# A two-layer mixer and feed-forward model: the dense feed-forward as seven half-token products for eight

## The diff under test

The dense feed-forward is cut into 17 units: 11 of gate and up (two hidden tiles of each) and 6 of down (four output tiles, over 8, 8 and 6 hidden tiles). A unit has two sides. In each side the weights are a 2 x 2 block matrix and the tokens are cut into two halves of 144; seven products of 3 or 4 matmuls of 144 columns take the place of eight (Winograd's form of Strassen's method). There are 924 matmuls of 144 columns. VectorE makes four sums of weight blocks for each side (up to 512 columns each) one unit ahead, and four sums of token halves for each of the four moving operands. ScalarE copies the partial sums in PSUM to SBUF at four points of the chain, and VectorE adds three further partial sums to them. The two halves of a gate-up unit are multiplied, or a down unit is added to X, in operations of two tiles. The loops are unrolled. The first unit's weights are loaded, and summed, during the mixer's output product.

```diff
+HALF = T // 2
+CHUNKS = ((0, 8), (8, 16), (16, 2 * FT))
+STEPS = ((0, 1), (1, 1), (0, 2), (0, 6), (1, 2), (1, 6), (0, 5), (0, 7), (1, 5), (1, 7), (0, 4), (0, 3), (1, 4), (1, 3))
+STEP_AT = {step: n + 1 for n, step in enumerate(STEPS)}
+SUM_STEPS = ((0, 1), (1, 1), (0, 3), (0, 2), (1, 2), (1, 3), (0, 4), (1, 4))
+SUM_AT = {step: n + 1 for n, step in enumerate(SUM_STEPS)}
+DENSE = ([("gu", i) for i in range(5)] + [("down", (0, c)) for c in range(2)] + [("gu", i) for i in range(5, FT)] +
+         [("down", (c, i)) for c in (1, 2) for i in range(2)])
+ND = len(DENSE)
+FIRST_SLOT = [0 if u % 3 == 0 else 2 * (u % 3) for u in range(ND)]
+FIRST_SLOT[-2:] = [2, 0]
...
-        hid = at(7000, FT, T)
-        sil = at(10200, 3, T)
+        HID = [at(9642, 8, T), at(4158, 8, T)]
+        HIDT = [at(0, 4, 4, HALF), at(11946, 4, 4, HALF)]
+        XT = at(6462, 4, 4, HALF)
+        WSUM = [[at(14250 + 2 * SLOT * i + SLOT * side, 4, SLOT // 4) for side in range(2)] for i in range(2)]
...
+        def dense_bank(side, product):
+            return {1: 0, 6: 0, 7: 0, 4: 0, 2: 2, 5: 4, 3: 4}[product] + side
...
+                    sp.wait_ge(*rw_y(l))
+                    dense_load(0)
...
-                    with sp.Fori(0, NDENSE) as e:
-                        inner = turns.loop(e, FT + KT)
-                        for f in range(FT):
-                            load(inner, a["gu"][bass.ds(e * FT + f, 1)].rearrange("a p n -> p (a n)"), SLOT)
-                        for d in range(KT):
-                            load(inner, a["down"][bass.ds(e * KT + d, 1)].rearrange("a p n -> p (a n)"), FT * P)
-                    turns.after(NDENSE, FT + KT, 1)
+                    for u in range(1, ND):
+                        dense_load(u)
...
             def feed_forward():
-                with pe.Fori(0, NDENSE) as e:
-                    inner = turns.loop(e, FT + KT)
-                    for f in range(FT):
-                        s = slab(inner)
-                        pe.wait_ge(h_done.sem, e * FT + (f + (2 if f < 2 else 1)))
-                        for w in range(2):
-                            for k in range(KT):
-                                if f == 0 and w == 0:
-                                    pe.wait_ge(*nm_xn(1, k + 1))
-                                w0 = P * (KT * w + k)
-                                last = mm(ps[:, 2 * (f % 3) + w, 0:T], ring[:, s, w0:w0 + P], xn[:, k, :],
-                                          start=(k == 0), stop=(k == KT - 1))
-                            last.then_inc((slot_fr[s] if w else g_done).sem, 1)
-                    for d in range(KT):
-                        s = slab(inner)
-                        pe.wait_ge(y_done.sem, e * KT + (d + 1))
-                        for f in range(FT):
-                            if d == 0:
-                                pe.wait_ge(h_done.sem, e * FT + (CREDIT_H + f + 1))
-                            last = mm(ps[:, 6 + d % 2, 0:T], ring[:, s, P * f:P * f + P], hid[:, f, :],
-                                      start=(f == 0), stop=(f == FT - 1))
-                        last.then_inc(slot_fr[s].sem, 1)
-                turns.after(NDENSE, FT + KT, 1)
+                tok = 0
+                for u, (kind, which) in enumerate(DENSE):
+                    first_of = kind == "gu" and which == 0 or kind == "down" and which[1] == 0
+                    for side, product in STEPS:
+                        a11, a12, a21, a22 = dense_blocks(u, side)
+                        whole, sums = moving(u)
+                        n, low, high = pairs_of(u), slice(0, HALF), slice(HALF, T)
+                        if product == 1:
+                            if u > 0:
+                                pe.wait_ge(*part_copied(u - 1, side, 4))
+                            for m in range(2):
+                                if kind == "gu" or m == side:
+                                    pe.wait_ge(*dense_loaded(u, m))
+                            if kind == "down" and first_of and side == 0:
+                                pe.wait_ge(d_end.sem, ENDED[1 + max(v for v in range(u) if DENSE[v][0] == "gu" and
+                                                                    hidden_chunk(DENSE[v][1]) == which[0])])
+                        if product == 2 and u > 0:
+                            pe.wait_ge(*part_added(u - 1, side, 0))
+                        if product == 5 and u > 0:
+                            pe.wait_ge(*part_added(u - 1, side, 2))
+                        if product in (6, 7, 4):
+                            pe.wait_ge(*part_copied(u, side, {6: 1, 7: 2, 4: 3}[product]))
+                        if product in (6, 5, 7, 3):
+                            pe.wait_ge(*weights_summed(u, side, {6: 2, 5: 1, 7: 3, 3: 4}[product]))
+                        if first_of and side == 0 and product in (6, 7, 4):
+                            pe.wait_ge(*tokens_summed(tok, {6: 2, 7: 3, 4: 4}[product]))
+                        if product == 3:
+                            pe.wait_ge(*part_added(u, side, 1))
+                        for k in range(n):
+                            if u == 0 and side == 0 and product in (1, 2):
+                                pe.wait_ge(*nm_xn(1, k + 1 + (n if product == 2 else 0)))
+                            c = slice(P * k, P * k + P)
+                            left, right = {
+                                1: (a11[:, c], whole[:, k, low]),
+                                2: (a12[:, c], whole[:, n + k, low]),
+                                3: (weight_sum(u, side, 4)[:, c], whole[:, n + k, high]),
+                                4: (a22[:, c], sums[:, 3, k, :]),
+                                5: (weight_sum(u, side, 1)[:, c], sums[:, 0, k, :]),
+                                6: (weight_sum(u, side, 2)[:, c], sums[:, 1, k, :]),
+                                7: (weight_sum(u, side, 3)[:, c], sums[:, 2, k, :]),
+                            }[product]
+                            last = mm(ps[:, dense_bank(side, product), 0:HALF], left, right,
+                                      start=(k == 0 and product in (1, 2, 5)), stop=(k == n - 1), skip_group_check=True)
+                        last.then_inc(d_prod.sem, 1)
+                    tok += first_of
+                pe.wait_ge(*part_copied(ND - 1, 1, 4))
+                pe.wait_ge(*part_added(ND - 1, 1, 2))
...
             def feed_forward():
-                with act.Fori(0, NDENSE) as e:
-                    for f in range(FT):
-                        act.wait_ge(g_done.sem, e * FT + (f + 1))
-                        A(sil[:, f % 3, :], ps[:, 2 * (f % 3), 0:T], ACT.Silu).then_inc(s_done.sem, 1)
-                turns.after(NDENSE, FT + KT, 1)
+                for u, (kind, _) in enumerate(DENSE):
+                    rows_ = [part_rows(u, side) for side in range(2)]
+                    def copy(side, n):
+                        act.wait_ge(*product_done(u, side, (1, 6, 7, 4)[n - 1]))
+                        to = (rows_[side][:, 0, 0:HALF], rows_[side][:, 0, HALF:T], rows_[side][:, 1, HALF:T],
+                              rows_[side][:, 1, 0:HALF])[n - 1]
+                        A(to, ps[:, dense_bank(side, 1), 0:HALF], ACT.Silu if n == 4 and side == 0 and kind == "gu" else ACT.Copy)\
+                            .then_inc(d_copy.sem, 1)
+                    if u >= 2:
+                        act.wait_ge(d_end.sem, ENDED[u - 1])
+                    for n in (1, 2, 3):
+                        for side in range(2):
+                            copy(side, n)
+                    copy(0, 4)
+                    if kind == "gu":
+                        act.wait_ge(*part_added(u, 0, 1))
+                        A(rows_[0][:, 1, HALF:T], rows_[0][:, 1, HALF:T], ACT.Silu)
+                        act.wait_ge(*part_added(u, 0, 2))
+                        A(rows_[0][:, 0, :], rows_[0][:, 0, :], ACT.Silu).then_inc(d_copy.sem, 1)
+                    copy(1, 4)
...
+                    if l == 0 and d == 0:
+                        dve.wait_ge(st_rw.sem, 32)
+                        dve.wait_ge(st_rws.sem, 32)
+                    if l == 0 and d < 4:
+                        weight_sums(0, 2 * d, 2 * d + 2)
...
+            def token_sums(count, whole, sums, n):
+                low, high = slice(0, HALF), slice(HALF, T)
+                b11, b12, b21, b22 = (whole[:, r, c] for r in (slice(0, n), slice(n, 2 * n)) for c in (low, high))
+                t1, t2, t3, t4 = (sums[:, i, 0:n, :] for i in range(4))
+                if count == 0:
+                    dve.wait_ge(*nm_xn(1, KT // 2))
+                TT(t1, b12, b11, SUB).then_inc(d_sum.sem, 1)
+                if count == 0:
+                    dve.wait_ge(*nm_xn(1, KT))
+                dve.wait_ge(*tokens_summed(count, 1))
+                TT(t2, b22, t1, SUB).then_inc(d_sum.sem, 1)
+                TT(t3, b22, b12, SUB).then_inc(d_sum.sem, 1)
```

(203 more changed lines are left out.)

## The program it belongs to

```python
def _swiglu(h, wg, wu, wd):
    return (jax.nn.silu(h @ wg) * (h @ wu)) @ wd
...
        if l % 2 == 0:
            yp = yp + _swiglu(_rmsnorm(yp, norm_ffn[l]), ffn_w_gate[i], ffn_w_up[i], ffn_w_down[i])
            ys = ys + _swiglu(_rmsnorm(ys, norm_ffn[l]), ffn_w_gate[i], ffn_w_up[i], ffn_w_down[i])
```

## Where the time went without the edit

| | |
|---|---|
| profiled execution's own time | not listed apart; the three runs took 1603.9, 1604.85 and 1601.77 us |
| span in the trace | 1601.7 us |
| TensorE matmul busy | 1562.3 us, 98% of the span |
| TensorE weight load busy | 1242.8 us, 78% |
| VectorE busy | 519.1 us, 32% |
| ScalarE busy | 287.8 us, 18% |
| dense feed-forward, first to last matmul | 463.0 to 719.3 us of the span |
| VectorE busy from 463.0 to 719.5 us | 7.41 + 4.09 + 4.58 + 3.78 = 19.9 us |
| granted TensorE clock in that stretch | 1.00 |

### One profiled run, no edit

One profiled execution on the slowest core, in us unless ns is written; L12 is line 12 of the kernel. 1 busy time (PEld: TensorE's weight loads), 2 busy tenths in 40 slices (PEclk: granted clock), 3 DMA queues, 4 the chain that ended last, 5 costly groups with the idle time before them and its releaser, 6 DMA issues.

```text
span 1601.7 us, 38624 instructions
## 1 busy us (share of the span) xinstructions
PE 1562.3 (98%) x17385; PEld 1242.8 (78%) x17385; DVE 519.1 (32%) x1266; ACT 287.8 (18%) x628; POOL 50.6 (3%) x62
## 2 busy tenths in 40 slices
PE   8999999999999999999999999999999999999987
PEld 6888776887777777777877777877788797798766
DVE  5133357634110000014234266633241231222113
ACT  1432114122110000012331124121120000000001
POOL 1000010100000000000000000200000000000000
PEclk9999999999999999999999999999999999999999
DMA  8324334212534344345224344124878898889980
GB/s 330 106 106 139 138 130 125 81 42 71 208 108 141 106 161 140 113 154 211 93 98 165 109 156 115 42 61 157 342 269 317 315 344 281 330 323 337 354 353 32
DMA packets 59315, 288.50 MB, mean 180 GB/s; under 512 B 21592, under 2 KB 22296, under 8 KB 32664
## 3 DMA queue, kind: packets, MB, share of 16 engines
q1 hardware_dynamic: 48344, 268.10, 46.4%
q0 software_dynamic: 2272, 15.73, 2.7%
q10 hardware_dynamic: 8544, 2.33, 1.0%
HBM read 275.24 MB, written 10.89 MB: 179 GB/s over the span
## 4 chain that ended last, share of the span: by engine, by line
PE 94%; DVE 2%; issue 1%; DMA 1%; ACT 1%; DVEq 0%; ACTq 0%
PE ps L1422 16%; PE ps L842 15%; PE ps L1298 11%; PE ps L1534 11%; PE ps L1499 7%; PE ps L1305 5%; PE ps L1543 5%; PE ps L1361 4%; PE ps L834 3%; PE ps L1154 2%; PE ps L1447 2%; DMA ring<-in_mix 1%; PE ps L852 1%; PE ps L1130 1%; PE ps L890 1%
## 5 line engine op out<-in xcount | busy, mean ns | idle before, releaser
L842 PE MATMUL ps<-xn,ring 128*128 128x288 f32 x928 | 235.5, 410 | 0.0
L842 PEld LDWEIGHTS ps<-xn,ring 128*128 128x128 f32 x928 | 174.2, 191 | 49.7 <-issue 2.8
L1298 PE MATMUL ps<-xn,ring 128*128 128x288 f32 x768 | 203.0, 412 | 0.9 <-ACT gate L1850 0.4
L1298 PEld LDWEIGHTS ps<-xn,ring 128*128 128x128 f32 x768 | 142.1, 190 | 48.9 <-issue 11.7
L1534 PE MATMUL ps<-xn,ring 128*128 128x288 f32 x704 | 171.1, 406 | 0.7 <-DVE xn L1993 0.7
L1534 PEld LDWEIGHTS ps<-xn,ring 128*128 128x128 f32 x704 | 133.7, 190 | 37.7 <-issue 0.8
L1422 PE MATMUL ps<-y_ml,arena 128*64 128x96 f32 (+5 forms) x3584 | 141.6, 242 | 11.7 <-issue 11.1
L1422 PEld LDWEIGHTS ps<-y_ml,arena 128*64 128x64 f32 x3584 | 138.8, 140 | 16.2 <-issue 16.2
L1499 PE MATMUL ps<-arena,mixed 128*32 128x256 f32 x2024 | 111.5, 379 | 1.3 <-issue 1.3
L1499 PEld LDWEIGHTS ps<-arena,mixed 128*32 128x32 f32 x2024 | 66.3, 110 | 43.4 <-issue 2.2
L1543 PE MATMUL ps<-arena,ring 128*128 128x288 f32 x352 | 85.7, 406 | 0.0
(11 more groups left out here) (476 smaller groups left out, 1647.6 us busy)
## 6 DMA issues: line engine op xcount, KB each, us to landing
arena<-in_egu SPq DMA_DIRECT2D x56, 1024.0 KB, 6.2
ring<-in_mix SPq DMA_DIRECT2D x46, 1024.0 KB, 5.1
arena<-in_edown SPq DMA_DIRECT2D x40, 1024.0 KB, 5.8
ring<-in_mix SPq DMA_DIRECT2D x48, 768.0 KB, 4.3
ring<-in_egu SPq DMA_DIRECT2D x32, 1024.0 KB, 6.3
ring<-in_gu SPq DMA_DIRECT2D x22, 1024.0 KB, 4.9
ring<-in_down SPq DMA_DIRECT2D x16, 704.0 KB, 4.1
arena<-in_C POOLq DMA_DIRECT2D x2, 2048.0 KB, 8.0
```

Source lines behind the costliest of these rows:

```text
L842: last = mm(bank[:, 0:T], ring[:, s, w0:w0 + P], (xn if n else xgain)[:, k, :], start=(k == 0), stop=(k == KT - 1))
L1298: last = mm(ps[:, bank, 0:T], ring[:, s, P * k:P * k + P], xn[:, k, :], start=(k == 0), stop=(k == KT - 1))
```

## Expected

The prediction took the dense feed-forward to be bound by TensorE alone; -29.5 us of matmul time, +2 of waits, +1 at the start and +3.5 at the end gave -23 us, so 1581 us, range 1573 to 1594 us.

## Measured

| | before | after |
|---|---|---|
| median us (lowest to highest) | 1602.84 (1600.14 to 1604.85), 4 runs | 1580.68 (1577.33 to 1582.88), 4 runs |
| span in the trace | 1601.7 | 1581.1 |
| TensorE matmul busy | 1562.3 | 1538.5 |
| TensorE weight load busy | 1242.8 | 1270.9 |
| VectorE busy | 519.1 | 639.8 |

A forecast was written before the change was run, and what follows sets the result against it.

The forecast's parts named there:

- -29.5 us of matmul time: Dense feed-forward on TensorE: 1848 instructions of 144 columns at an estimated 123 ns take 227 us, 29.5 us less.
- +2 us of waits in the units: Feed-forward units: sums a unit ahead and ordered products let few waits reach TensorE; 2 us allowed for all units.
- +1 us at the start: Start of the feed-forward: token sums wait for all of xn and hold back the fourth product by about 1 us.
- +3.5 us at the end: End of the feed-forward: late residual adds, then ScalarE squares and scalings before the norm's sums, about 3.5 us formerly hidden.
- a full weight load still hiding behind half the columns: TensorE matmuls: it should hide, since runs with 128 moving columns advance at 112 and 109 ns an instruction.
- 8 to 9 us of VectorE in a unit of 13.8 us: Each feed-forward unit: VectorE's sums, adds and products take 8 to 9 us beside 13.8 us on TensorE.
- The strongest way to a slower kernel: Feed-forward units: VectorE's in-order queue holds TensorE 2 us in each, 34 us more, about 1613 us; chance of slower 0.05.
- weight sums: VectorE in each feed-forward unit: eight sums of weight blocks at 0.69 us each, 5.5 us.
- part adds: VectorE in each feed-forward unit: six adds of about 0.3 us each, an estimate.
- wide adds: VectorE's residual adds in the feed-forward, estimated at 0.75 to 1.5 us; two come late at the end.
- the two late pairs of tiles of X: End of the feed-forward: the residual comes in two late pairs, with part add and two wide adds, within about 3.5 us.

## Looking back

### Why the prediction came true, and the term that was too small

The prediction was 1581 us (1573 to 1594), from -29.5 us of matmul time, +2 us of waits in the units, +1 us at the start and +3.5 us at the end. The kernel measured 1580.68 us, a ratio of 0.9856 [0.9836, 0.9877]. The direction and its cause came as forecast; that the total agrees to 0.3 us is partly luck, because one term was half of what was measured and other differences made up for it.

**The main cause: TensorE's matmul time.** TensorE alone bounded the dense feed-forward, at a clock of 1.00 and next to no idle time. 528 matmuls of 288 columns became 924 of 144, or 1056 instructions at 243 ns became 1848 at 123. The prediction said that it scaled 123 ns from 243 ns; half of 243 is 121.5, and the 1.5 ns more were not derived. Its ground for a full weight load still hiding behind half the columns, runs of 128 columns that advance at 109 to 112 ns, held. The trace has 224.3 us for 1824 instructions, 123.0 ns. The stretch fell from 256.3 to 229.0 us. With an eighth product put back into every unit, the kernel took 1614.66 us and its stretch 261.2 us: 32.2 us for 264 instructions, the same pace, and 0.6% slower than the kernel before. So one product in eight is worth some 32 us here, and it is all that the change gains. Some 3 us of it are lost because two instructions of 144 columns take 246 ns where one of 288 took 243, another 1.7 us at the start and 7.0 us at the end.

The Trainium skill, "TensorE: Matmul & The Clock Gate", section "Back-to-back issue gap", gives N / 2.4 + 2.5 ns for an isolated matmul of N columns at full clock, and warns that pairs of weight load and matmul are slower at small N (81 ns at 128 columns instead of about 56). If a float32 instruction of 144 columns counts as 288 (an assumption that also fits the traces' 243 ns for 288 columns and 109 ns for 128), the formula gives an estimate of 122.5 ns, and the trace agrees with 123.0. The slowdown of the pairs doesn't show here.

**VectorE and ScalarE stay hidden.** The prediction counted 8 to 9 us of VectorE in a unit of 13.8 us, and allowed 2 us of waits for all units. VectorE was busy for 134.2 us over the 17 units, 7.9 us each, and there were no waits: between the first unit's token sums and the last matmul TensorE waits for nobody. With four more sums a unit, 32 us more of VectorE in the stretch, the kernel took 1581.94 us. The strongest way to a slower kernel, VectorE's queue holding every unit by 2 us, is thereby ruled out. ScalarE's work was not varied; that it costs nothing is read from the missing waits alone. The sizes held too: weight sums 686 ns for 690 expected, part adds 304 ns for 300, wide adds 755 ns for 750. The Trainium skill, "VectorE: DVE Perf Modes", section on the TRN2 errata, has (N + 151) / 0.96 ns for a float32 add of N columns, and 691 ns for 512; for 576 the formula gives an estimate of 757 ns. The measured 686 and 755 ns agree within 1%.

**The start cost 1.7 us and not 1.** The fourth product waits for the second token sum, which waits for all of xn. The first 24 instructions took 4.69 us instead of 3.0. A low clock of 0.64 in these 4.7 us added almost nothing: in the kernel with four more weight sums a unit the clock was 1.00 there, and the fourth product still started 4.5 us after the first.

**The end was the step that missed: +3.5 us forecast, +7.0 us measured.** The prediction put the late end down to the two late pairs of tiles of X: VectorE's add of a last partial sum, its two adds to X, then ScalarE's squares and scalings. It left out that ScalarE is busy with copies until the end, and that TensorE's clock can fall. ScalarE takes its work in order, and the norm stands behind its last copy. In the kernel before it had idle time between tiles and squared each as it came. Now a table load of 1.28 us and then the work on all tiles come after the last copy, 0.76 us a tile, although four tiles had been complete 8 us earlier. (VectorE squares the eighth tile; scaling is ScalarE's for all.) TensorE has only small matmuls with gaps meanwhile, the granted clock falls to 0.64 to 0.65, and the ten instructions behind the sums take 4.31 instead of 2.70 us.

With ScalarE's work on four tiles moved into the last unit, the stretch to the spread of the norm's scale shrank by 4.7 us, the clock stayed at 1.00, and the kernel took 1574.64 us. By that trace the 7.0 us are 3.0 us for the four tiles in the queue, 2.4 us for the late pairs and 1.6 us for the clock. The table load stood on the path for 1.4 us of the 7.0, and no kernel that moves it alone was run. So what the prediction had named cost less than its 3.5 us, and what it left out cost 4.6 us. With filler matmuls in that time instead, the clock stayed at 1.00 too, and the ten instructions took 2.70 us, but the kernel as a whole was not faster (1581.46 us).

**Where the luck is.** In the traces the terms are -29.0 us of matmul time at 123 ns, 0 of waits, +1.7 and +7.0 us: -20.3 us where the prediction had -23. The stretch also starts 0.7 us later and the rest of the kernel is 1.0 us shorter, which makes 20.6 us; no cause was sought for these two, and the start moves by as much between kernels (462.52 to 464.03 us). The medians differ by 22.2 us. The prediction started from a median of 1603.9 us, and with one more run that median is 1602.84. Together these differences hide the 2.7 us by which the terms were wrong.

### What to carry to other kernels

Where TensorE alone bounds a stage and its operands are float32, a product saved is worth its full time, if the sums and copies can be made a unit ahead on engines that are idle: here, by the traces, 20.6 of the 32 us that the eighth product costs were kept. First look at what a full weight load needs beside the shorter matmul, in a run of matmuls of that size in the same trace. Then write down each in-order queue at the border of the new stage: work that used to fill the gaps between tiles comes in one block once the last unit's copies stand in front of it. A table load that used to lie in idle time can land at the head of that block. And a TensorE that has little to do meanwhile can pay a second time with its clock.

### What the runs showed of the hardware

- The granted clock fell in the traces in which TensorE ran only 64 small matmuls with gaps for 6.0 to 6.7 us, and the cost shows in the instructions behind: ten of 288 columns took 2.70 us at 1.00, 3.73 us in the kernel with the eighth product, 4.31 us in the changed kernel, where the clock is 0.64 over 4.6 us, and 5.17 us with four more weight sums a unit, at 0.51, which is close to the lower level throughout. The Trainium skill, "TensorE: Matmul & The Clock Gate", section "What's actually happening", has the two levels, 1.2 and 2.4 GHz, and ties the fall to idle time; the kernel with the filler matmuls agrees.
- The fall varies between runs of the same instructions. At the start of the stretch the clock was 0.64 in the changed kernel and 1.00 in the one with the squares moved, whose program is the same up to there. The fourth product started 4.69 and 4.51 us after the first: a low clock cost at most 0.2 us where the inputs set the pace.
- ScalarE's table load took 1.28 us before and after the change. 46 us ahead of the end it lay in idle time; directly ahead of the squares it held them for 1.4 us. In the kernel with the squares of four tiles moved, they ran ahead of it.
- TensorE's weight loads were busy through the whole stretch, 224.08 of 224.30 us, each 189 ns long and started every 123 ns. They overlap, and what they can have held up is at most the 1.5 ns by which 123.0 exceeds half of 243.
